# The order of the high and the low matmul in the tile that closes an accumulation

## The edit

In a closing tile the low matmul stood ahead of the high one, which carried `stop`. Now the high one goes first, as in all other tiles, and the low one carries `stop`. The same is done in the second place that closes blocks, in the output projection of the attention.

```diff
                     hi = w_hi[slot][:, n * P:(n + 1) * P]
                     lo = w_lo[slot][:, n * P:(n + 1) * P]
-                    if not last:
-                        nc.tensor.matmul(bank, hi, moving[:, kt, :], start=first, stop=False)
-                        op = nc.tensor.matmul(bank[:, S:2 * S], lo, moving[:, kt, 0:S], start=False, stop=False)
-                    else:
-                        nc.tensor.matmul(bank[:, S:2 * S], lo, moving[:, kt, 0:S], start=False, stop=False)
-                        op = nc.tensor.matmul(bank, hi, moving[:, kt, :], start=False, stop=True)
+                    nc.tensor.matmul(bank, hi, moving[:, kt, :], start=first, stop=False)
+                    op = nc.tensor.matmul(bank[:, S:2 * S], lo, moving[:, kt, 0:S], start=False, stop=last)
                 op.then_inc(units_done, 1)
...
                     hi, lo = w_hi[n][:, t * P:(t + 1) * P], w_lo[n][:, t * P:(t + 1) * P]
-                    if not last_tile:
-                        nc.tensor.matmul(bank, hi, moving[:, kt, :], start=first, stop=False)
-                        op = nc.tensor.matmul(bank[:, S:2 * S], lo, moving[:, kt, 0:S], start=False, stop=False)
-                    else:
-                        nc.tensor.matmul(bank[:, S:2 * S], lo, moving[:, kt, 0:S], start=False, stop=False)
-                        op = nc.tensor.matmul(bank, hi, moving[:, kt, :], start=False, stop=True)
+                    nc.tensor.matmul(bank, hi, moving[:, kt, :], start=first, stop=False)
+                    op = nc.tensor.matmul(bank[:, S:2 * S], lo, moving[:, kt, 0:S], start=False, stop=last_tile)
                 return op
```

## The computation

```python
def conv_ffn(h, w_gate, w_up, conv_w, conv_b, w_down):
    g = h @ w_gate
    g = lax.conv_general_dilated(g, ...) + conv_b.astype(g.dtype)
    return (jax.nn.silu(g) * (h @ w_up)) @ w_down

def reference(...):
    for i in range(DEPTH):
        if i % N_MIXERS == 0:
            h = h + gmlp_chunk_mixer(rms_norm(h, a_ln[j]), ...)
        else:
            h = h + dilated_attention_mixer(rms_norm(h, b_ln[j]), ...)
        h = h + conv_ffn(rms_norm(h, ffn_ln[i]), ...)
    return rms_norm(h, final_ln)
```

## Where the time went without the edit

| what | before |
| --- | --- |
| time, median of 3 (lowest to highest) | 2314.38 us (2314.14 to 2314.61) |
| profiled execution: time, span | 2315.18 us, 2313.4 us |
| TensorE matmuls: busy, share of the span | 2293.3 us, 99% |
| weight loads: busy, share | 1996.2 us, 86% |
| VectorE busy, ScalarE busy | 1487.3 us (64%), 1275.1 us (55%) |
| TensorE's waits for other engines, summed | 13.3 us |
| chain of waits: high, low matmuls of ordinary tiles | 58%, 29% of the span |
| chain of waits: high, low matmuls of closing tiles | 3%, 2% of the span |
| closing tiles: on X, hid, GX, OX | 280, 32, 16, 16 (344) |
| mean granted clock of TensorE | 0.996 |

### Profiler output for the unedited kernel

How to read it: one execution, slowest core, us unless ns; L and a number is a source line. 1 busy time by engine, 2 the same in 40 slices (tenths; PEclk the granted TensorE clock), 3 DMA queues, 4 the chain that set the end, 5 groups by cost and what they waited for, 6 DMA issues and landing times.

```text
span 2313.4 us, 38095 instructions
## 1 busy us (share of the span) xinstructions
PE 2293.3 (99%) x13098; PEld 1996.2 (86%) x13098; DVE 1487.3 (64%) x1764; ACT 1275.1 (55%) x1587; POOL 104.3 (5%) x85
## 2 busy tenths in 40 slices
PE   8999999999999999999999999999999999999998
PEld 6888888888888888888888888888888888888887
DVE  6578666666666655556666666686666666654443
ACT  5455466666666644445554555556666666654443
POOL 3122100000000000000000000010000000000000
PEclk8999999999999999999999999999999999999999
DMA  6545555555555555555555555555555555555554
GB/s 236 190 160 163 189 184 182 185 187 188 184 187 185 186 187 186 186 186 193 171 169 170 163 164 171 165 168 188 188 183 189 183 189 182 183 189 188 185 184 134
DMA packets 115477, 419.21 MB, mean 181 GB/s; under 512 B 12832, under 2 KB 12960, under 8 KB 115168
## 3 DMA queue, kind: packets, MB, share of 16 engines
q1 hardware_dynamic: 114192, 413.43, 54.9%
q0 software_dynamic: 512, 2.95, 0.4%
q10 hardware_dynamic: 720, 2.10, 0.2%
HBM read 416.33 MB, written 2.10 MB: 181 GB/s over the span
## 4 chain that ended last, share of the span: by engine, by line
PE 95%; DVE 2%; POOL 1%; issue 1%; DMA 1%; ACT 1%; ACTq 0%; DVEq 0%; POOLq 0%
PE acc L1023 58%; PE acc L1024 29%; PE acc L1027 3%; PE acc L1026 2%; DVE X L740 1%; POOL vsum L398 1%; PE sc_ps L1164 0%; PE sc_ps L1144 0%; PE sc_ps L1151 0%; DVE w_lo L724 0%; DMA h<-x_t 0%; DMA raw<-w_stream 0%; PE sc_ps L1159 0%; PE sc_ps L1143 0%; PE misc L1135 0%
## 5 line engine op out<-in xcount | busy, mean ns | idle before, releaser
L1023 PE MATMUL acc<-X,w_hi 128*128 128x512 f32 x4200 | 1504.4, 401 | 7.4 <-DVE X L740 6.2
L724 DVE TENSOR_TENSOR w_lo<-raw,w_hi 128x1024 fp32r<-128x1024 f32 x784 | 968.8, 1242 | 538.5 <-ACT w_hi L435 537.8
L1024 PE MATMUL acc<-X,w_lo 128*128 128x256 f32 x4200 | 1182.8, 282 | 0.0
L435 ACT ACTIVATE w_hi<-raw 128x1024 fp32r<-128x1024 f32 x784 | 825.5, 1058 | 478.8 <-PE acc L1024 379.7
L1023 PEld LDWEIGHTS acc<-X,w_hi 128*128 128x128 f32 x4200 | 792.1, 189 | 188.6 <-DVE w_lo L724 5.4
L1024 PEld LDWEIGHTS acc<-X,w_lo 128*128 128x128 f32 x4200 | 797.1, 190 | 11.9
L1023 PE MATMUL acc<-hid,w_hi 128*128 128x512 f32 x1376 | 487.5, 398 | 0.0
L1024 PE MATMUL acc<-hid,w_lo 128*128 128x256 f32 x1376 | 387.5, 282 | 0.0
L1023 PEld LDWEIGHTS acc<-hid,w_hi 128*128 128x128 f32 x1376 | 259.3, 188 | 62.3
L1024 PEld LDWEIGHTS acc<-hid,w_lo 128*128 128x128 f32 x1376 | 258.5, 188 | 1.4
L445 ACT ACTIVATE hc<-acc 128x512 f32<-128x512 f32 x104 | 62.1, 597 | 163.6 <-PE acc L1027 163.4
(11 more groups left out here) (161 smaller groups left out, 1330.1 us busy)
## 6 DMA issues: line engine op xcount, KB each, us to landing
raw<-w_stream SPq DMA_DIRECT2D x784, 512.0 KB, 3.5
out<-out_sb SPq DMA_DIRECT2D x8, 256.0 KB, 2.9
h<-x_t ACTq DMA_DIRECT2D x3, 512.0 KB, 7.0
WS<-ws_t POOLq DMA_DIRECT2D x1, 1024.0 KB, 8.2
BS<-bs_row POOLq DMA_DIRECT2D x1, 1024.0 KB, 11.3
mask<-mask_d POOLq DMA_DIRECT2D x1, 576.0 KB, 3.9
h<-x_t ACTq DMA_DIRECT2D x2, 256.0 KB, 4.7
rope<-rope_d POOLq DMA_DIRECT2D x1, 256.0 KB, 3.0
```

The source lines that it names most:

```text
L435: nc.scalar.activation(w_hi[slot][:, :], raw[slot][:, :], ACT.Copy).then_inc(hi_ready, 1)
L724: nc.vector.tensor_tensor(w_lo[slot][:, :], raw[slot][:, :], w_hi[slot][:, :], ALU.subtract)\
L1023: nc.tensor.matmul(bank, hi, moving[:, kt, :], start=first, stop=False)
L1024: op = nc.tensor.matmul(bank[:, S:2 * S], lo, moving[:, kt, 0:S], start=False, stop=False)
```

## Expected

TensorE was taken to bound the kernel where the change acts. With 344 closings at 0.00 us each and no gain from other engines, the forecast was 2314.3 us, range 2311.8 to 2316.8 us.

## On the chip

The kernel needs nearly the same time, 0.39% less.

| what | before | changed |
| --- | --- | --- |
| median (lowest to highest), executions | 2314.57 us (2314.14 to 2315.53), 6 | 2305.56 us (2303.96 to 2307.21), 6 |
| ratio, 95% interval | | 0.9961 (0.9951 to 0.9971) |
| profiled execution: time, span | 2315.18 us, 2313.4 us | 2305.63 us, 2303.9 us |
| mean granted clock | 0.996 | 0.996 |

In these six executions the changed kernel was 9.0 us faster.

A forecast was written before the change was run, and what follows sets the result against it.

The forecast's parts named there:

- The closing tile's own time: Across a block's closing, matmul starts were to span 0.47 us before and 0.47 to 0.48 us after.
- The size of the change: Whole kernel: no gain or loss expected, 2314.3 us; within 0.2% had chance 0.90.
- The sum is 344 x 0.00 us: Over the 344 closing tiles whose two neighbours are swapped, 280 on X, each was to change by 0.00 us.
- The waits: TensorE's waits over the whole run: 13.3 us, nearly all for first X tiles after a norm, not at block ends.
- The mirror case: In the old closing tiles, a dearer low-to-low step would now be gone, giving 2311 us.
- The evacuation and the semaphore: At a block's end, the last matmul ends at 610.09 us in either order, so other engines gain nothing.

## Afterwards

### Why the prediction was wrong

**The main cause.** The kernel's tiles on X follow each other at one of two spacings, 0.347 or 0.353 us, at a full granted clock and with no wait between them. With high and low matmuls strictly alternating, either spacing lasted through the whole gate and up projection of a layer: 2541 matmuls in 440 us in one trace of the changed kernel, 2492 in another. The old closing tile, low-low-high-high, breaks the alternation every 16 tiles: in the trace of the kernel before, all 14 closings that met the short spacing, with only tiles on X and no wait around them, turned it into the long one. In the changed kernel the second layer's gate and up projection could therefore stay at the short spacing: 2541 instead of 2493 matmuls in 440 us. Over the stage's 88 x 16 = 1408 tiles the difference between 440 / 1270.5 and 440 / 1246.5 us per tile, 0.0067 us, makes 9.4 us, where the profiled execution's span is 9.5 us shorter and the median 9.0 us lower. With the new order in that stage alone the kernel took 2304.5 to 2305.7 us in four of five executions, where the kernel before took 2313.1 to 2315.5 in all of 49. With one closing in the middle of that stage put back in the old order, nine of ten executions took 2309.1 to 2311.4 us, between the two levels, and the trace of one shows the spacing change at that tile, there from the long one to the short.

**The closing tile's own time: right.** I held that low-low-high-high and high-low-high-low cost the same, by a block of 16 tiles that took 5.65 us with its closing and 16 x 0.353 without. The traces confirm it: where the spacing was long in both kernels, the first layer's gate and up projection, 2493 matmuls ran in the 440 us of either.

**The size of the change: wrong in the step that made it local.** "The sum is 344 x 0.00 us" took the spacing of ordinary tiles, 0.353 us, as given whatever stands around them, and asked only what changes inside the closing tile. The term that was missing is the spacing of the other fifteen tiles. It could have been read from the trace of before: from 1573.32 to 1577.48 us that kernel ran twelve tiles at 0.347 us and lost this at the next closing. I looked only at windows in which the long spacing held. The waits were misread as well, though nothing hangs on it: I put nearly all of the 13.3 us down to the first X tiles after a norm, and those account for 6.6 us.

**The mirror case: a wrong mechanism with the right sign.** I gave 2311 us for a dearer low-to-low step that would go away. In the old closing the steps low to low and low to high are 0.12 us each, as behind any other low matmul, also in the kernels with single old closings; nothing was paid there.

**The evacuation and the semaphore: right.** I held that nothing changes in when the other engines may empty the banks, and that TensorE waits no less. The waits of TensorE add up to 13.5 us after and 13.3 before.

**The range.** 2311.8 to 2316.8 us held none of the six times on record, but it holds all nine long executions of twelve that were taken later. Taken together, the changed kernel ran 9 times at 2304 to 2307 us and 9 times at 2314 to 2317: it has two times, and a median of few executions gives one or the other. That those nine lie in the range is no credit to the prediction, which knew of one spacing only. Why six came out quick in a row and then three of twelve is open. The twelve ran on another chip than the kernel with the new order in one stage alone, which was quick in four of five; on which chip the six ran is not on record, and whether the chip matters was not tested. In the two traces of the changed kernel the difference begins at the entry of the stage: both come to it at 0.353 us, TensorE waits 1.3 us there for an X tile, and behind the wait one goes on at the short spacing and the other at the long one. What in it decides was not found.

**The spacing beside the isolated figure.** The Trainium skill's page "TensorE: Matmul & The Clock Gate", section "Back-to-back issue gap", gives N / 2.4 + 2.5 ns for an isolated matmul, an estimate of 216 + 109 = 325 ns for one tile's pair. It says that in a stream of weight loads and matmuls the spacing is set by both operations, at about 131 ns for a matmul of 512 columns. Both spacings of this case, 347 and 353 ns per tile, lie above the estimate, and a matmul of 512 columns took 230 to 241 ns to the next start, not 131; here the measurement decides. The share of the weight loads in the spacing was not isolated by any run here. That one stream has two spacings is shown by this case's traces.

### What to carry to other kernels

When an engine is busy 99% of the span, the step between its instructions is itself a quantity to be measured, over the whole run and not in one window: count instructions per equal stretch, stage by stage, and ask whether the same code runs at one rate everywhere. A regular order of instructions may hold a quick rhythm that an odd pair in every sixteenth place breaks, so a rearrangement that is neutral on paper can still move a whole stage. And a gain of 0.4% from a few executions that agree may be one of two levels; run the kernel again before it is booked.

### What the runs showed of the hardware

- Matmuls of 512 and 256 columns in turn, each with a new 128x128 weight load, went at 0.347 or at 0.353 us per pair on the same code, data shapes and granted clock (1.00), for 88 blocks without a change.
- The spacing can differ between executions of one program: 2541 or 2492 matmuls in the same 440 us, with 2305.63 and 2314.07 us in all.
- At the long spacing the step from a high matmul to the low one repeats every three tiles (0.241, 0.236, 0.233 us), at the short one it is 0.230 us.
- One low-low-high-high sequence moved the stream from the short spacing to the long one (at 1569.8 us of one trace) and from the long to the short (at 1814.1 us of another), and once did nothing (at 1609.8 us). In every case the point of the pattern told which. Over the traces of the kernel before and of the experiments, of the sequences with only tiles on X and no wait around them, all 28 that met the short spacing ended it, all 42 behind a 0.233 step of the long one started it, and none of 331 behind the other two steps did. Why is open.
- In the first stage that reads the hidden activations instead of X (830 to 1030 us) the count was 1135, 1134 and 1134 in 200 us in the traces of the kernel before and of both executions of the changed one, 0.353 us per tile; the short spacing was not seen there. Why is open.
